# One layer of a hybrid decoder: attention tiles walked long and short in turn, the combine's matmul order turned, and three groups of loads moved

## The diff under test

Five edits. (1) `tile_at` gives tiles 15, 0, 14, 1, ... in place of 15, 14, ..., 0. (2) The merge weights and the zero store are issued after the third q tile load, inside the attention block. (3) In the merge stage the taps and their bias are loaded ahead of the x tile, and the router weights are loaded after the taps have been copied. (4) In the combine TensorE does the projection Q of the tile before between the transposes and the gate product of the present tile. (5) ScalarE copies pT at the end of its step, after the sigmoid, and VectorE waits for Q itself.

```diff
@@ -599,7 +599,7 @@
 
     with ExitStack() as ctx:
         S = Sems(nc, ctx, "s")
-        s_b, s_a, s_z = S("high"), S("done"), S("zeroed")
+        s_b, s_a = S("high"), S("done")
         block = ctx.enter_context(nc.Block())
 
         @block.scalar
@@ -610,17 +610,9 @@
             for g in range(NKV):
                 nc.scalar.copy(K.keyA[0:HD, g, :], K.keyB[0:HD, g, :].bitcast(F32))
 
-        @block.sync
-        def _(sp):
-            load_merge_weights(sp, K, 0)
-
-            sp.wait_ge(s_z, 1)
-            sp.dma_start(K.y_d[NE * P:, :].rearrange("(b p) n -> p b n", p=P),
-                         K.zero_row[:, :].unsqueeze(1).to_broadcast([P, MAX_BLK - NE, D])).then_inc(K.s_zero, 16)
-
         @block.vector
         def _(dve):
-            nc.vector.memset(K.zero_row[:, :], 0.0).then_inc(s_z, 1)
+            nc.vector.memset(K.zero_row[:, :], 0.0)
             for g in range(NKV):
                 dve.wait_ge(s_b, g + 1)
                 nc.vector.tensor_tensor(K.keyA[HD:P, g, :], K.kselT[0:HD, g, :],
@@ -632,7 +624,7 @@
 
 def tile_at(k):
 
-    return NT - 1 - k
+    return k // 2 if k % 2 else NT - 1 - k // 2
 
 
 def spans(k, br):
@@ -800,6 +792,10 @@
                     filled(sp, ("Q", t - 2, 1))
                     sp.wait_ge(s_aug, t - 1)
                 sp.dma_start(qrow[t % 2][:, :, :].rearrange("p h n -> p (h n)"), K.q_d[tile_at(t)]).then_inc(s_q[t % 2], 16)
+                if t == 2:
+                    load_merge_weights(sp, K, 0)
+                    sp.dma_start(K.y_d[NE * P:, :].rearrange("(b p) n -> p b n", p=P),
+                                 K.zero_row[:, :].unsqueeze(1).to_broadcast([P, MAX_BLK - NE, D])).then_inc(K.s_zero, 16)
             sp.wait_ge(K.s_zero, 16)
 
         @block.gpsimd
@@ -1226,18 +1222,18 @@
 
         @block.scalar
         def _(act):
-            act.dma_start(xt[:, :], x_view[0]).then_inc(s_xl, 16)
             act.dma_start(h2[0:CW, 0:CONV], K.conv_w[0]).then_inc(s_cl, 16)
             act.dma_start(h2[0:NCH, CONV:CONV + P], K.conv_b[0].rearrange("(c p) -> c p", p=P)).then_inc(s_cl, 16)
+            act.dma_start(xt[:, :], x_view[0]).then_inc(s_xl, 16)
             act.dma_start(wa[:, :, :], K.w_attn_out[0].rearrange("(k p) n -> p k n", p=P)).then_inc(s_wa, 16)
             act.dma_start(wc[:, :, :], K.w_conv_out[0].rearrange("(k p) n -> p k n", p=P)).then_inc(s_wc, 16)
             act.dma_start(wo[:, :, :], K.w_out[0].rearrange("(k p) n -> p k n", p=P)).then_inc(s_wo, 16)
+            act.wait_ge(s_ct, 1)
+            nc.scalar.copy(cwT[:, :, :], T[0][:, :, 0:CW])
+            nc.scalar.copy(cbT[:, :], T[0][:, 0, 64:64 + NCH]).then_inc(s_cte, 1)
             act.dma_start(wr[:, :, 0:NG], K.w_router_group[0].rearrange("(k p) n -> p k n", p=P)).then_inc(s_wo, 16)
             act.dma_start(wr[:, :, NG:NL], K.w_router_expert[0].rearrange("(k p) n -> p k n", p=P))\
                 .then_inc(s_wo, 16)
-            act.wait_ge(s_ct, 1)
-            nc.scalar.copy(cwT[:, :, :], T[0][:, :, 0:CW])
-            nc.scalar.copy(cbT[:, :], T[0][:, 0, 64:64 + NCH]).then_inc(s_cte, 1)
 
             def sigmoids(j, half):
                 act.wait_ge(s_ga, 4 * j + 2 * half + 2)
@@ -1890,50 +1886,57 @@
                 if now:
                     act.wait_ge(s_x3, j + 1)
                     nc.scalar.activation(junk[:, :], x3[:, :], ACT.Square, accum_out=ssq[:, :]).then_inc(s_ssq, 1)
-                    act.wait_ge(s_t, 3 * j + 1)
-                    nc.scalar.copy(pT[:, :, :], TP[:, 0:KP, :]).then_inc(s_hT, 1)
                     for n in range(2):
                         act.wait_ge(s_t, 3 * j + n + 2)
                         nc.scalar.copy(hT[:, 4 * n:4 * n + 4, :], T[n][:, :, :]).then_inc(s_hT, 1)
                 if last:
                     act.wait_ge(s_ga, 2 * j)
                     nc.scalar.activation(gt[:, :], gt[:, :], ACT.Sigmoid).then_inc(s_gs, 1)
+                if now:
+                    if last:
+                        act.wait_ge(s_q, 2 * j)
+                    nc.scalar.copy(pT[:, :, :], TP[:, 0:KP, :]).then_inc(s_hT, 1)
             lag1(act, Chain(act, c_x[1]), step)
 
         @block.tensor
         def _(pe):
             def step(j, now, last):
-                if not now:
-                    return
-                pe.wait_ge(s_ld, 32 * j + 32)
-                for k in range(KP):
-                    lastt = nc.tensor.transpose(TP[:, k, :], p[:, ts(k, P)], K.ident[:, :])
-                lastt.then_inc(s_t, 1)
-                pe.wait_ge(s_h, j + 1)
-                for n in range(2):
-                    for k in range(4):
-                        lastt = nc.tensor.transpose(T[n][:, k, :], h3[:, ts(4 * n + k, P)], K.ident[:, :])
+                if now:
+                    pe.wait_ge(s_ld, 32 * j + 32)
+                    wait_if(pe, s_hT, 3 * j)
+                    for k in range(KP):
+                        lastt = nc.tensor.transpose(TP[:, k, :], p[:, ts(k, P)], K.ident[:, :])
                     lastt.then_inc(s_t, 1)
-                if isinstance(j, int) and j == 0:
-                    pe.wait_ge(K.s_wpl, 32)
-                pe.wait_ge(s_hT, 3 * j + 1)
-                wait_if(pe, s_gm, 2 * j)
-                for b in range(2):
-                    for k in range(KP):
-                        lastt = nc.tensor.matmul(Q[b][:, :], pT[:, k, :], wp[:, k, ts(b, 512)],
-                                                 start=(k == 0), stop=(k == KP - 1))
-                    lastt.then_inc(s_q, 1)
-                pe.wait_ge(s_hT, 3 * j + 3)
-                for b in range(2):
-                    for k in range(KD):
-                        lastt = nc.tensor.matmul(G[b][:, :], hT[:, k, :], wg[:, k, ts(b, 512)],
-                                                 start=(k == 0), stop=(k == KD - 1))
-                    lastt.then_inc(s_g, 1)
+                    pe.wait_ge(s_h, j + 1)
+                    for n in range(2):
+                        for k in range(4):
+                            lastt = nc.tensor.transpose(T[n][:, k, :], h3[:, ts(4 * n + k, P)], K.ident[:, :])
+                        lastt.then_inc(s_t, 1)
+                    if isinstance(j, int) and j == 0:
+                        pe.wait_ge(K.s_wpl, 32)
+                if last:
+                    pe.wait_ge(s_hT, 3 * j)
+                    pe.wait_ge(s_gm, 2 * j)
+                    for b in range(2):
+                        for k in range(KP):
+                            lastt = nc.tensor.matmul(Q[b][:, :], pT[:, k, :], wp[:, k, ts(b, 512)],
+                                                     start=(k == 0), stop=(k == KP - 1))
+                        lastt.then_inc(s_q, 1)
+                if now:
+                    pe.wait_ge(s_hT, 3 * j + 2)
+                    if last:
+                        pe.wait_ge(s_ga, 2 * j)
+                    for b in range(2):
+                        for k in range(KD):
+                            lastt = nc.tensor.matmul(G[b][:, :], hT[:, k, :], wg[:, k, ts(b, 512)],
+                                                     start=(k == 0), stop=(k == KD - 1))
+                        lastt.then_inc(s_g, 1)
             lag1(pe, Chain(pe, c_x[2]), step)
 
         @block.vector
         def _(dve):
             c = Chain(dve, c_dve)
+            dve.sem_inc(s_gm, 2)
             dve.wait_ge(s_c, 32)
 
             def step(j, now, last):
@@ -1958,9 +1961,10 @@
                                                 ALU.add).then_inc(s_ga, 1)
                     dve.wait_ge(s_gs, j)
                     for b in range(2):
+                        dve.wait_ge(s_q, 2 * (j - 1) + b + 1)
                         nc.vector.tensor_tensor(gt[:, ts(b, 512)], Q[b][:, :], gt[:, ts(b, 512)],
                                                 ALU.mult).then_inc(s_gm, 1)
-                    dve.wait_ge(s_gm, 2 * j)
+                    dve.wait_ge(s_gm, 2 * j + 2)
                     dve.wait_ge(s_st, 16 * j)
                     nc.vector.tensor_tensor(o[:, :], gt[:, :], keep[:, :], ALU.add).then_inc(s_o, 1)
                 if now:
```

## What the kernel has to compute

```python
h = rmsnorm(x, attn_norm_g);  z = h @ w_in          # x: 2048 x 1024, float32
q = rmsnorm(z[..., :512]);    kc, vc = compress(...);  k_sel, k_win = rmsnorm(...)
# attention over three kinds of keys: compressed blocks, the 8 best of 32 blocks, a window of 512
attn = g0 * softmax(q kc) vc + g1 * softmax(q k_selected) v + g2 * softmax(q k_window) v
y_a = attn @ w_attn_out
y_c = silu(layernorm(causal_conv31(glu(z)) + conv_b)) @ w_conv_out
x = x + (sigmoid(gA) * y_a + sigmoid(gC) * y_c) @ w_out
x = x + hier_moe(rmsnorm(x))                        # top group of 4, then top 2 of its 8 experts
gate = sigmoid(rmsnorm(x) @ w_ple_gate + b_ple_gate)
x = x + gate * (p @ w_ple_proj)                     # p: 2048 x 256
```

## Baseline

| | |
|---|---|
| median of 3 runs | 4472.98 us (4471.73 to 4474.85) |
| profiled execution | 4475.32 us, span 4473.7 us |
| TensorE (PE) | 3937.9 us, 88% |
| VectorE (DVE) | 1666.0 us, 37% |
| ScalarE (ACT) | 944.5 us, 21% |
| GpSimd (POOL) | 450.5 us, 10% |

### One profiled run, no edit

How to read it: one execution, slowest core, us unless ns; L and a number is a source line. 1 busy time by engine, 2 the same in 40 slices (tenths; PEclk the granted TensorE clock), 3 DMA queues, 4 the chain that set the end, 5 groups by cost and what they waited for, 6 DMA issues and landing times. The chain is left out here.

```text
span 4473.7 us, 38101 instructions
## 1 busy us (share of the span) xinstructions
PE 3937.9 (88%) x12454; PEld 2008.5 (45%) x12455; DVE 1666.0 (37%) x4251; ACT 944.5 (21%) x1824; POOL 450.5 (10%) x596
## 2 busy tenths in 40 slices
PE   6999984999998887489999999769999999997887
PEld 3555572555554544134444444434444444443333
DVE  1111102555555554576677766530000000002332
ACT  1111102444444444001011101101111111111222
POOL 1111141121212211000000000000000000001110
PEclk9999955999999998699999999879999999998999
DMA  3111124000000000401101111248555476473221
GB/s 130 54 42 52 38 44 195 5 8 8 8 8 8 10 10 17 149 30 48 48 31 42 47 48 34 78 168 317 210 212 203 147 259 253 157 274 135 92 85 69
DMA packets 178890, 421.90 MB, mean 94 GB/s; under 512 B 11733, under 2 KB 40409, under 8 KB 178808
## 3 DMA queue, kind: packets, MB, share of 16 engines
q1 hardware_dynamic: 145808, 311.96, 20.1%
q10 hardware_dynamic: 20200, 62.61, 3.6%
q0 software_dynamic: 12800, 46.27, 3.0%
HBM read 332.81 MB, written 88.01 MB: 94 GB/s over the span
## 5 line engine op out<-in xcount | busy, mean ns | idle before, releaser
L1406 DVE SCALAR_TENSOR_TENSOR d_conv_acc<-d_conv_in,d_conv_tapsT,d_conv_acc 128x128 f32<-128x128 f32 x2040 | 541.0, 345 | 0.0
L465 PE MATMUL a_Z<-w_proj,a_hT 128*128 128x512 f32 (+1 forms) x1280 | 506.2, 556 | 0.7 <-ACT a_hT L342 0.7
L1309 PE MATMUL d_G<-w_merge,d_hT 128*128 128x512 f32 x1024 | 449.7, 597 | 25.9 <-ACT d_conv_biasT L1240 25.9
L1752 PE MATMUL e_Y<-w_down,e_hT 128*128 128x512 f32 x752 | 333.9, 597 | 33.9 <-issue 33.9
L465 PEld LDWEIGHTS a_Z<-w_proj,a_hT 128*128 128x128 f32 x1280 | 242.7, 191 | 253.5 <-issue 238.4
L1734 PE MATMUL e_G<-w_gate,e_xT 128*128 128x512 f32 x752 | 333.4, 596 | 0.9 <-DVE e_xT L1783 0.9
L1738 PE MATMUL e_U<-w_up,e_xT 128*128 128x512 f32 x752 | 330.4, 592 | 0.0
L1015 ACT ACTIVATE b_pT_ring<-b_X 128x512 f32<-128x512 f32 x412 | 245.9, 597 | 361.3 <-PE b_X L937 275.3
L1309 PEld LDWEIGHTS d_G<-w_merge,d_hT 128*128 128x128 f32 x1024 | 194.0, 192 | 259.1 <-issue 233.1
L952 PE MATMUL b_O<-b_pT_ring,vsel 128*65 128x512 f32 x544 | 293.6, 632 | 1.0 <-ACT b_pT_ring L1015 1.0
L1787 DVE TENSOR_TENSOR e_h_rows<-e_U,e_silu 128x512 f32<-128x512 f32 x47 | 32.5, 692 | 620.3 <-PE e_U L1738 620.3
(11 more groups left out here) (352 smaller groups left out, 4667.7 us busy)
## 6 DMA issues: line engine op xcount, KB each, us to landing
w_gate<-in_w_exp_gate SPq DMA_DIRECT2D x32, 2048.0 KB, 11.4
w_up<-in_w_exp_up SPq DMA_DIRECT2D x32, 2048.0 KB, 16.4
w_down<-in_w_exp_down SPq DMA_DIRECT2D x32, 2048.0 KB, 22.0
y_d<-e_y_rows ACTq DMA_DIRECT2D x47, 512.0 KB, 9.0
y_d<-zero_row SPq DMA_DIRECT2D x1, 16384.0 KB, 52.1
w_proj<-in_w_in SPq DMA_DIRECT2D x4, 2048.0 KB, 14.8
a_x_rows<-in_x SPq DMA_DIRECT2D x16, 512.0 KB
hT_d<-a_hT SPq DMA_DIRECT2D x16, 512.0 KB, 2.6
```

What stands on the lines that cost most here:

```text
L465: last = nc.tensor.matmul(Z[n][:, 0:m], hT[:, k, :], w[:, k, o:o + m], start=(k == 0), stop=(k == KD - 1))
L1309: last = nc.tensor.matmul(G[b][:, :], hT[:, k, :], K.wm[half][:, k, ts(b, HALF)], start=(k == 0), stop=(k == KD - 1))
L1406: ins = nc.vector.scalar_tensor_tensor(acc[:, k, :], src, cwT[:, k, t:t + 1], acc[:, k, :], ALU.mult, ALU.add)
L1752: last = nc.tensor.matmul(Y[b][:, :], hT[:, k, :], wd[par][:, k, ts(b, 512)], start=(k == 0), stop=(k == KF - 1))
```

## On the chip

Change in run time: -3.2%.

The changed kernel takes 4331.42 us (median of 4 runs, 4330.58 to 4332.44), against 4473.56 us for the kernel before in the same comparison: a ratio of 0.968 (95% interval 0.967 to 0.970), 142 us faster. The profiled execution has a span of 4330.3 us; that of before was 4473.7 us.

A forecast was written before the change was run, and what follows sets the result against it. The prediction took TensorE to set the time in attention, at the merge stage's start and in the combine. Its terms, 42 + 5 + 24 + 78 = 149 us off 4473, gave 4324 us, range 4292 to 4350.

The forecast's parts named there:

- the combine: Combine: the 4.4 us waits for VectorE before the projection go and the projection speeds up; 78 us off.
- the start of the merge stage: Merge stage: TensorE's 25.9 us wait for ScalarE, held issuing router loads, goes; 24 us off.
- the order of the tiles: Attention: long tiles hide short tiles' opening chains, but long tiles' window-maximum jobs fall under few scores; 5 us off.
- 24.5 less 19.3 = 5.2 us: Combine: a tile takes 19.3 us in place of 24.5, a gain of 5.2 us, 15 times.
- 66.3 + 26 = 92 us: Combine: 66.3 us of waits before the projection, and 26 us from 15 projections each 1.8 us faster.
- VectorE's chain and TensorE's cycle would meet: Combine: rows of h complete 18.8 us after a gate product, TensorE's cycle is 18.7 us; taken as 19.3 us a tile.
- The start of attention: Attention start: with q tiles first, TensorE's 56.0 us wait ends at the last query-buffer clearing; about 42 us off.
- Slower by over 0.2%: Whole kernel: VectorE's bursts uncovered at seven short-to-long steps cost over 20 us each, 150 in all; 4480 us, chance 0.01.

## Afterwards

### Why the prediction was right, and where its terms were off

The forecast was 4324 us, with a range of 4292 to 4350; the kernel took 4331.4. The total was close partly by luck: the combine gave 16 us more than its term, the start of the merge stage 14 less and the order of the tiles 9 less.

**The main cause is the combine, 94.4 of 143.4 us between the two traces.** With the combine alone put back the kernel took 4428.4 us, 97.0 more. TensorE used to wait 4.42 us a tile, 66.3 us in all, until VectorE had freed the banks of the projection, and the pause also cost it its clock. The forecast had this mechanism right and gave 78 us. The term that it sized too small is the gain of a tile, 24.5 less 19.3 = 5.2 us. From the second tile's transposes to the last tile's, a tile took 25.0 us on average before (350.3 / 14) and 18.7 after (262.1 / 14), a gain of 6.3. One half of the difference is the tile that was read: behind the pause the projection took some 6.65 us in every third tile, and 5.25 in the one read. The other half is the tile after: the forecast had found 18.8 us for VectorE's chain and 18.7 for TensorE's cycle, added half a microsecond for their meeting, and that was not needed. These fourteen steps give 88 us, the first tile 1 and the last, which had its own pause, 5. The forecast's own sum of the waits and the slower projections, 66.3 + 26 = 92 us, which it gave up for the 78, came nearer.

By causes, the 94.4 us are 66.3 us of waits and 30.2 us of TensorE's busy time (329.2 to 299.0) for the same 800 matmuls, less some 3 us of new waits for the rows of h. The mean granted clock of the stage rose from 0.89 to 0.96. After the pause of 4.42 us the mean granted clock over the projection was 0.70 in one tile and 0.54 in another, between the levels of 1.2 and 2.4 GHz, and 1.00 in the gate product behind it; without the pause it was 1.00 over the projection too. The Trainium skill, "TensorE: Matmul & The Clock Gate", in the section "Part 1: The HAM clock gate", says that the throttled state is the engine's default and that activity releases it; the trace agrees.

**That VectorE's chain and TensorE's cycle would meet was right.** Rows of h come 18.8 us apart in the tile shown, and TensorE waits about 0.3 us for them in nine of the tiles. With the projection moved behind the gate product instead, in the old combine, the kernel took 4342.9 us and the stage 334.3: removing the wait, with the clock that it cost, is worth 84.8 us, and covering ScalarE's copies of the transposed rows the other 9.6.

**The start of attention was right: 42 us forecast.** TensorE had waited 56.0 us for the first q tile behind 20 MB of other transfers. After, the wait ends with GpSimd's last memset, and TensorE starts 43.3 us sooner, 0.8 of it from the stages ahead. With those transfers put back ahead of the q tiles TensorE started 42.6 us later and the kernel took 4371.1 us, 39.7 more. Moved under attention the transfers cost nothing that the traces show: attention lasted 1048.0 us with them and the old order of tiles, and 1047.7 before.

**The order of the tiles went the other way: 5 us forecast as a gain, 4 us lost.** The forecast named both sides, the short tiles' opening chains covered and the long tiles' window maxima uncovered, and gave the first more weight. With the old order put back in the changed kernel attention fell from 1051.8 to 1048.0 us. TensorE's waits for the window maxima are 49.2 us with the alternating order and 39.5 with the falling one, with waits of 4.5 us where a long tile opens behind a short one; the 7.6 us for the choice of blocks that went are not enough. In the total the two orders could not be told apart (4329.5 and 4331.4 us).

**The start of the merge stage was oversized: 24 us forecast, 10 measured.** Here the forecast had the path wrong. It took the wait of 25.9 us behind the router loads as the last obstacle and said that the constants "may land a little later than the taps". They landed 20 us later: VectorE waits for all seven constants ahead of the first convolution, the last, 16 KB, landed 21.8 us after its issue, and the convolution began 27.2 us into the stage, with the taps ready after 7.4. Before, that transfer landed some 25 us into the stage, hidden under the 37.6 us to the convolution's start. With the wait for the constants moved behind the first convolution the kernel took 4317.7 us, and merge to experts fell from 2259.2 to 2242.2 us. TensorE itself did start early, 10.0 us into the stage and not 37.5, but with a gate product, and then it waited for the convolution: 32.8 us of idle time in place of 16.1.

In 100 us from just before the start of the stage the queue with the constants and the queue with most of the weights took like shares of the DMA engines, 22.0% and 25.1%: the constants landed while megabytes of weights were moving beside them. That the weights held them up is likely and not shown, as no run took the weights away. The 10 us are read from two traces, with some 3 us of spread; no run put the loads of this stage back, nor told the taps' earlier load from the later router loads. In the totals the three parts put back alone sum to 97.0 + 39.7 - 2.0 = 134.7 of 142 us, which leaves about 7 for it.

**Slower by over 0.2% was given 0.01.** It would have needed 20 us lost at each step from a short to a long tile; the whole alternating order cost 4 us.

### What to carry to other kernels

When the wait that ends last is removed, list every other wait of the same instruction and when each of them ends: the gain stops at the next one, here at a memset that ends 13.5 us into a wait of 56.0, and at a 16 KB constant that lands 20 us behind the taps. Where a pipelined loop pauses TensorE, price the pause with the slower matmuls behind it, and over the whole loop, since one tile may be the mild one. A transfer that nothing needs soon belongs behind the loads that the next stage starts with, under work that hardly uses the DMA.

### What was not expected of the hardware

The same pause of 4.42 us cost the following eight matmuls different amounts, in a pattern of three tiles: 6.35 to 6.67, 5.40 and 5.14 to 5.30 us, against 3.60 without it. What sets the pattern is not shown.

One copy of VectorE took five times its usual 0.57 us. In the changed kernel it runs beside an operation of GpSimd, and the two end together, at 700.5 us:

```profile
697.27 3.20 POOL L823 TENSOR_TENSOR b_keyA_win<-kwinT,b_keyB_win 64x1280 fp32r<-64x1280 f32 x1
...
697.65 2.85 DVE L1090 COPY b_q_extra<-b_q_tile 128x16 f32<-128x16 f32 x1
```

In the trace of before GpSimd's operation ran while VectorE had no work yet, in 2.87 us, and the same copy, 40 us later, took 0.57. The changed kernel with the old order of tiles shows the same as above, 2.85 us for the copy and 3.21 for GpSimd's operation. The Trainium skill, "SBUF — State Buffer", section "SBUF: two separate sides", says that VectorE and GpSimd share a pair of ports as an exclusive lock, held by one of them for a whole instruction, where VectorE runs in a two-port mode or reads two operands from SBUF. The copy's end beside GpSimd's agrees with it, though no run here tried the copy apart. The same section says that DMA transfers do not contend with the engines' ports. That agrees with attention, which lasted 1048.0 us with 20 MB moved under it and 1047.7 without.
